# Attention of a hybrid trunk: V as the stationary operand in two column halves, another order of query tiles, the recurrent output scaled on VectorE, output weights loaded in two groups

## The edit

V becomes the stationary operand, 128x64, and a transposed block of 128x128 streams through it. The differential head writes PSUM partitions 0 to 63 and the latent head of the same tile writes partitions 64 to 127, in alternation, so that each pair of matmuls holds the two column halves of the array. The result is the transposed output, so for each head pair ScalarE copies it (128x1024) from PSUM to SBUF, TensorE transposes it back in eight blocks, and VectorE scales it from there in four pieces. The tiles run from 0 to 7 in one head pair and from 7 to 0 in the next, with the differential and the latent unit of one tile side by side. Score maps of up to 512 columns take one PSUM bank instead of two. GpSimd's four operations on the recurrent output become two on VectorE, among the first units of attention. Four of the eight output weight blocks are loaded one head pair earlier, and the splitting of all eight is spread over units 72 to 94 of the 96. Two idle matmuls are issued after the first scores and two ahead of the last turn.

```diff
-DIFF_TILES = [7, 0, 6, 1, 5, 2, 4, 3]
-MLA_TILES = [0, 7, 1, 6, 2, 5, 3, 4]
-UNITS = [unit for p in range(DH) for d, m in zip(DIFF_TILES, MLA_TILES) for unit in ((0, p, d), (1, p, m))]
+UNITS = [(kind, p, i if p % 2 == 0 else T - 1 - i) for p in range(DH) for i in range(T) for kind in range(2)]
 NU = len(UNITS)
 PAIR = NU // DH
 
 
+WO_AT = {4: 72, 5: 74, 6: 76, 7: 78, 0: 87, 1: 89, 2: 93, 3: 94}
+WO_ORDER = sorted(WO_AT, key=WO_AT.get)
+WO_OF = {u: k for k, u in WO_AT.items()}
...
+def number_turns():
+
+    order, after = [], []
+    for u in range(NU):
+        if u > PAIR and u % PAIR == 3:
+            order += [("o", 2 * (u // PAIR) - 2 + half) for half in range(2)]
+        order += [("p", CHUNKS_BEFORE[u] + k) for k in range(len(chunks_of(u)))]
+        after.append(len(order))
+    order += [("o", 2 * DH - 2 + half) for half in range(2)]
+    return order, {k: n for n, k in enumerate(order)}, after
+
+
+TURNS, TURN, TURNED = number_turns()
+
+
+def place_scores():
+
+    places, holder, b = [], {}, 0
+    for s, n in enumerate(UNITS[u][2] + 1 for u in range(NU) for _ in range(maps_of(u))):
+        size = 1 if n <= 4 else 2
+        b += (b % size)
+        b %= 4
+        banks = range(b, b + size)
+        places.append((b, max([holder[k] + 1 for k in banks if k in holder], default=0)))
+        for k in banks:
+            holder[k] = s
+        b = (b + size) % 4
+    return places
+
+
+PLACES = place_scores()
...
-        WO_HI = [76, 80, 84, 88, 92, 48, 52, 96]
+        WO_HI = [92, 48, 52, 96, 76, 80, 84, 88]
...
-                sp.wait_ge(pe_s, MAPS_BEFORE[PAIR * (DH - 1)])
-                src = a["rows"][bass.ds(l, 1), R_G2:R_G2 + KC, :].rearrange("o r p -> o (r p)")
-                sp.dma_start(g2row, src.to_broadcast([P, D])).then_inc(s_wr, 16)
-                for k in range(KC):
+                def load_out(k):
+
                     src = w_out[bass.ds(l, 1), k * P:k * P + P, :].rearrange("o p c -> (o p) c")
                     sp.dma_start(w_out_sb[k][:, 0, :], src).then_inc(s_wout, 16)
+
+                for k in range(4, KC):
+                    load_out(k)
+                sp.wait_ge(pe_s, MAPS_BEFORE[PAIR * (DH - 1)])
+                for k in range(4):
+                    load_out(k)
 
                 sp.wait_ge(pe_s, MAPS_BEFORE[NU - 1])
...
-                pool.wait_ge(l_dv, L_INV)
-                for f in range(2):
-                    nc.gpsimd.tensor_tensor(yl[:, f, :], yl[:, f, :], l_t3[:, 0, :], ALU.mult).then_inc(pl_yl, 1)
-                for f in range(2):
-                    pool.wait_ge(pl_yl, f + 1)
-                    nc.gpsimd.tensor_scalar(yl[:, f, :], yl[:, f, :], prm[:, R_LOUT + f:R_LOUT + f + 1], None,
-                                            ALU.mult).then_inc(pl_yl, 1)
...
+                def copy_o(p):
+
+                    act.wait_ge(pe_v, PAIRED_BEFORE[T * (p + 1)])
+                    if p >= 1:
+                        act.wait_ge(pe_t, TURN["o", 2 * p - 1] + 1)
+                    A(oT, PS[:, 6 * 512:8 * 512], ACT.Copy).then_inc(a_oc, 1)
 
                 def square_o(h):
...
+                    if u % PAIR == 1 and u > 1:
+                        copy_o(u // PAIR - 1)
                     p_out(u)
-                    j = u - PAIR * (DH - 1) - 7
-                    if 0 <= j < KC:
-                        if j == 0:
-                            act.wait_ge(s_wout, 16 * KC)
-                        if WO_HI[j] in (52, 96):
-                            act.wait_ge(pe_s, MAPS_BEFORE[NU])
-                        A(wo_hi[j].bitcast(F32R), w_out_sb[j], ACT.Copy).then_inc(a_wh, 1)
-                    if u % PAIR in (3, 5) and u >= PAIR:
-                        square_o(2 * (u // PAIR) - 2 + (u % PAIR == 5))
-                act.wait_ge(pe_v, CHUNKS_BEFORE[NU])
+                    if u in WO_OF:
+                        k = WO_OF[u]
+                        act.wait_ge(s_wout, 64 if k >= 4 else 128)
+                        act.wait_ge(pe_s, MAPS_BEFORE[NU if k in (2, 3) else PAIR * (DH - 1) if k < 2 else PAIR * (DH - 2)])
+                        A(wo_hi[k].bitcast(F32R), w_out_sb[k], ACT.Copy).then_inc(a_wh, 1)
+                    if u % PAIR in (6, 9) and u >= PAIR:
+                        square_o(2 * (u // PAIR) - 2 + (u % PAIR == 9))
...
+                        if u >= 6 - 2 * kind:
+                            dve.wait_ge(pe_t, TURNED[u - 6 + 2 * kind])
+                        o = PLACES[s][0] * 512
+                        V.tensor_tensor_reduce(Pm[k][:, 0:nk], PS[:, o:o + nk],
...
                 def o_out(h):
 
-                    p, kind = h // 2, h % 2
-                    dve.wait_ge(pe_v, CHUNKS_BEFORE[PAIR * (p + 1) - 1 + kind])
-                    o = 64 * (p + DH * kind)
-                    chain[0] += 1
-                    V.memset(tmp1, 0.0).then_inc(dv_ch, 1)
-                    dve.wait_ge(dv_ch, chain[0])
-                    V.tensor_tensor(O[:, :, o:o + 64], bank(6 + kind).rearrange("p (t d) -> p t d", t=T),
-                                    spread(rinv[:, 2 * kind + p % 2, :, 0], 2, [P, T, 64]), ALU.mult).then_inc(dv_o, 1)
+                    p, half = h // 2, h % 2
+                    n = TURN["o", h]
+                    dve.wait_ge(pe_t, n + 1)
+                    if half == 0:
+                        chain[0] += 1
+                        V.memset(tmp1, 0.0).then_inc(dv_ch, 1)
+                        dve.wait_ge(dv_ch, chain[0])
+                    for kind in range(2):
+                        o, lo = 64 * (p + DH * kind), 4 * (half ^ kind)
+                        ins = V.tensor_tensor(O[:, lo:lo + 4, o:o + 64],
+                                              bank(4 + n % 2).rearrange("p (t d) -> p t d", t=4)[:, :, 64 * kind:64 * kind + 64],
+                                              spread(rinv[:, 2 * kind + p % 2, lo:lo + 4, 0], 2, [P, 4, 64]), ALU.mult)
+                    ins.then_inc(dv_o, 1)
...
+                def scale_lru(f):
+
+                    V.scalar_tensor_tensor(yl[:, f, :], yl[:, f, :], prm[:, R_LOUT + f:R_LOUT + f + 1], l_t3[:, 0, :],
+                                           ALU.mult, ALU.mult).then_inc(dv_yl, 1)
...
-                dve.wait_ge(pl_yl, 4)
                 dve.wait_ge(s_bias, 32)
+                dve.wait_ge(l_dv, L_INV)
                 for u in range(AHEAD):
                     bias_maps(u)
                 combine(0)
                 for u in range(NU):
                     p, r = u // PAIR, u % PAIR
-                    if p >= 1 and r in (1, 2):
-                        o_out(2 * p - 3 + r)
+                    if p >= 1 and r == 3:
+                        o_out(2 * p - 2)
+                        o_out(2 * p - 1)
                     if u + AHEAD < NU:
                         bias_maps(u + AHEAD)
                     if u + 1 < NU:
                         combine(u + 1)
-                    if p >= 1 and r in (4, 6):
-                        sum_o(2 * p - 2 + (r == 6))
-                    if p >= 1 and r == 8:
+                    if u in (8, 10):
+                        scale_lru(u // 2 - 4)
+                    if p >= 1 and r in (8, 11):
+                        sum_o(2 * p - 2 + (r == 11))
+                    if p >= 1 and r == 13:
                         scale_o(p - 1)
-                    j = u - PAIR * (DH - 1) - 8
-                    if 0 <= j < KC:
-                        dve.wait_ge(a_wh, NWI + j + 1)
-                        V.tensor_tensor(wo_lo[j].bitcast(F32R), w_out_sb[j], wo_hi[j], ALU.subtract).then_inc(dv_wl, 1)
+                    if u - 1 in WO_OF:
+                        k = WO_OF[u - 1]
+                        dve.wait_ge(a_wh, NWI + WO_ORDER.index(k) + 1)
+                        V.tensor_tensor(wo_lo[k].bitcast(F32R), w_out_sb[k], wo_hi[k], ALU.subtract).then_inc(dv_wl, 1)
...
+                def turn_o(p):
+
+                    for half in range(2):
+                        b = turned(TURN["o", 2 * p + half])
+                        for k in range(4):
+                            o = (4 * half + k) * P
+                            ins = TR(bank(b, k * P, k * P + P), oT[:, o:o + P], ident)
+                        ins.then_inc(pe_t, 1)
+
+                def pv(v):
+                    p, i = UNITS[2 * v][1], UNITS[2 * v][2]
+                    if v % T == 0 and p >= 1:
+                        pe.wait_ge(a_oc, p)
+                    for c, (lo, hi) in enumerate(chunks_of(2 * v)):
+                        r, s = CHUNKS_BEFORE[2 * v] + c, CHUNKS_BEFORE[2 * v + 1] + c
+                        pe.wait_ge(a_pt, s + 1)
+                        o = (i % 4) * P
                         for k in range(lo, hi):
-                            v = Vm[:, k, n, :] if kind else Vd[:, k, n * DVD:(n + 1) * DVD]
-                            ins = MM(bank(6 + kind, 64 * i, 64 * i + 64), PT[r % 4][:, (k - lo) * P:(k - lo) * P + P],
-                                     v, start=(k == 0), stop=(k == i))
```

(126 more changed lines are left out.)

## The program it belongs to

```python
# RG-LRU
return rms_norm(y.astype(u.dtype), out_g)
...
# differential attention, for each block of 128 queries; kv_end is the end of the block
s = jnp.einsum('bqhmd,bkhmd->bmhqk', q[:, q0:q1], k[:, :kv_end]).astype(f32) * scale + bias
p = jax.nn.softmax(s, axis=-1)
p_diff = p[:, 0] - lam * p[:, 1]
return jnp.einsum('bhqk,bkhd->bqhd', p_diff.astype(v.dtype), v[:, :kv_end])
...
# latent attention
s = jnp.einsum('bqhd,bkhd->bhqk', q[:, q0:q1], k[:, :kv_end]).astype(jnp.float32) * scale
p = jax.nn.softmax(jnp.where(allowed, s, -jnp.inf), axis=-1)
return jnp.einsum('bhqk,bkhd->bqhd', p.astype(v.dtype), v[:, :kv_end])
...
x = x + jnp.concatenate([y_lru, y_diff, y_mla], axis=-1) @ w_out[l]
```

## Where the time went without the edit

| | |
|---|---|
| time, median of 3 runs | 2064.55 us (2064.23 to 2065.88) |
| the profiled execution: its time, its span | 2063.05 us, 2061.1 us |
| PE busy | 1924.8 us (93%) |
| VectorE (DVE) busy | 1328.4 us (64%) |
| ScalarE (ACT) busy | 1086.5 us (53%) |
| GpSimd (POOL) busy | 370.4 us (18%) |
| granted TensorE clock, mean | 0.969 of full speed |

### Its profile

One profiled execution on the slowest core, in us unless ns is written; L12 is line 12 of the kernel. 1 busy time (PEld: TensorE's weight loads), 2 busy tenths in 40 slices (PEclk: granted clock), 3 DMA queues, 4 the chain that ended last, 5 costly groups with the idle time before them and its releaser, 6 DMA issues.

```text
span 2061.1 us, 29345 instructions
## 1 busy us (share of the span) xinstructions
PE 1924.8 (93%) x9946; PEld 1493.8 (72%) x9946; DVE 1328.4 (64%) x2591; ACT 1086.5 (53%) x2014; POOL 370.4 (18%) x326
## 2 busy tenths in 40 slices
PE   7999989999999999999489999899999999999991
PEld 4689658888787777776347896588887877777770
DVE  2566668888555766666355566688885658666664
ACT  3435358788211666666333444587881126666660
POOL 1000250000001233333120003400000012333330
PEclk9999989999999999999789999899999999999996
DMA  6023201213125999998640232021122269999978
GB/s 258 31 92 127 62 0 32 62 32 113 62 102 200 378 347 361 368 368 306 262 171 31 96 123 62 1 49 45 32 113 81 104 254 361 356 368 368 365 253 325
DMA packets 118608, 366.87 MB, mean 178 GB/s; under 512 B 19178, under 2 KB 27988, under 8 KB 118484
## 3 DMA queue, kind: packets, MB, share of 16 engines
q1 hardware_dynamic: 98900, 327.50, 44.7%
q0 software_dynamic: 18432, 33.60, 4.3%
q10 hardware_dynamic: 1152, 4.19, 0.5%
HBM read 323.28 MB, written 75.50 MB: 193 GB/s over the span
## 4 chain that ended last, share of the span: by engine, by line
PE 83%; DVE 7%; issue 3%; DMA 2%; ACT 2%; POOL 2%; PEldq 0%; ACTq 0%; SPq 0%; another core or an unknown queue 0%; POOLq 0%; DVEq 0%
PE PS L2184 16%; PE PS L1864 12%; PE PS L2205 10%; PE PS L2138 9%; PE PS L2030 7%; PE PS L2004 7%; PE PS L1832 5%; PE PS L2017 4%; PE PS L2169 3%; DVE mem L1433 1%; DMA mem<-in_exp_w 1%; PE PS L1948 1%; PE PS L1810 1%; PE PS L2084 1%; PE PS L1824 1%
## 5 line engine op out<-in xcount | busy, mean ns | idle before, releaser
L1697 DVE TENSOR_TENSOR w_up_low<-mem,w_up_high 128x2048 fp32r<-128x2048 f32 x128 | 287.6, 2289 | 195.5 <-ACT w_up_high L1062 195.4
L981 ACT ACTIVATE mem<-mem 128x1024 f32<-128x1024 f32 (+7 forms) x288 | 221.1, 770 | 85.4 <-DVE mem L1433 85.3
L1433 DVE CUSTOM_DVE_ANT_0 mem<-PS,mem 128x1024 f32<-128x1024 f32 (+7 forms) x288 | 210.6, 755 | 71.6 <-PE PS L2004 57.4
L1062 ACT ACTIVATE w_up_high<-mem 128x2048 fp32r<-128x2048 f32 x128 | 237.5, 1906 | 27.1 <-DMA mem<-in_exp_w 27.0
L2205 PE MATMUL PS<-mem 128*128 128x512 f32 x512 | 232.0, 596 | 2.5 <-ACT mem L1081 2.5
L2030 PEld LDWEIGHTS PS<-mem 128*128 128x128 f32 x1728 | 216.8, 192 | 21.8 <-issue 10.6
L671 POOL TENSOR_SCALAR mem<-mem 128x1 f32<-128x1 f32 (+3 forms) x90 | 22.2, 246 | 1145.1 <-ACT mem L926 401.6
L2184 PE MATMUL PS<-w_up_high,rows_high 128*128 128x512 f32 x512 | 223.0, 436 | 0.6 <-DVE rows_low L1705 0.5
L2030 PE MATMUL PS<-mem 128*128 128x64 f32 x1728 | 215.4, 270 | 0.0
L2184 PE MATMUL PS<-w_up_high,rows_low 128*128 128x512 f32 x512 | 200.2, 391 | 0.0
L2184 PE MATMUL PS<-w_up_low,rows_high 128*128 128x512 f32 x512 | 199.4, 389 | 0.0
(11 more groups left out here) (283 smaller groups left out, 3654.5 us busy)
## 6 DMA issues: line engine op xcount, KB each, us to landing
mem<-in_exp_w SPq DMA_DIRECT2D x192, 1024.0 KB, 15.3
mem<-y_rows SPq DMA_DIRECT2D x32, 512.0 KB, 7.8
mem<-in_w_in SPq DMA_DIRECT2D x6, 1536.0 KB, 7.0
k_stack<-qk_parts SPq DMA_DIRECT2D x36, 256.0 KB, 4.3
q_stack<-qk_parts SPq DMA_DIRECT2D x36, 256.0 KB, 6.4
out<-mem SPq DMA_DIRECT2D x2, 4096.0 KB, 15.0
mem<-in_w_out SPq DMA_DIRECT2D x16, 512.0 KB, 8.0
mem<-out SPq DMA_DIRECT2D x16, 512.0 KB, 4.3
```

The source lines that it names most:

```text
L981: A(v, v, ACT.Exp, bias=mxs[:, k:k + 1], scale=-1.0, accum_out=sums[:, k:k + 1]).then_inc(a_exp, 1)
L1062: A(w_up_hi[b % 2][c].bitcast(F32R), w_up[b % 4][c], ACT.Copy).then_inc(m_wh, 1)
L1433: V.tensor_tensor_reduce(Pm[u % NPM][m][:, 0:nk], PS[:, (s % 2) * 1024:(s % 2) * 1024 + nk], (mask if kind else dist)[:, SEQ - nk:SEQ], -1 ...
L1697: V.tensor_tensor(w_up_lo[b % 4][c].bitcast(F32R), w_up[b % 4][c], w_up_hi[b % 2][c], ALU.subtract).then_inc(m_wl, 1)
```

## On the chip

The edit hardly moved the run time (-0.17%).

The kernel takes 2060.94 us (2058.8 to 2062.94, 15 runs) against 2064.23 us (2062.49 to 2066.55, 15 runs) before: a ratio of 0.9983, 95% interval 0.9976 to 0.9990. It is 3.3 us faster where 48 were forecast.

The account below looks back on a forecast made before the run. TensorE was taken to set attention's pace, then three engines within 2 us of each other, near 33 us a pair. Per layer 19 + 3 + 6 - 4 = 24 us, 48 in all: 2016 us, between 1992 and 2046.

Parts of the forecast that it names:

- the forecast's own mechanism: Attention's product with V: two column halves side by side cut it from 15.6 to 7.8 us a pair, 19 us a layer.
- TensorE sets the pace before the change, and the two halves run side by side: Attention: TensorE busy 24.99 of 25 us; with halves overlapping, each record still costs about 0.108 us, an estimate.
- The rival named in the forecast: Attention: halves do not overlap, turn and stalls add about 3 us a pair; about 2086 us; chance of slower 0.07.
- A head pair falls from 36.2 to 33 us: Attention head pair: TensorE falls to about 29.3 us, VectorE makes 31.1; the pair settles near 33, 3.2 less.
- the bunched small tiles: Within a head pair: with three engines within 2 us of each other and small tiles bunched, it settles near 33 us.
- The output's copy and eight transposes fit into ScalarE's and TensorE's load: End of a head pair: ScalarE's 128x1024 copy adds 1.15 us, TensorE's eight transposes about 0.9 us.
- 2 us at the end of each layer: End of attention: the extra copy and turn perhaps cost 2 us per layer.
- Spreading the output weights gains 3 us a layer: Last head pair: VectorE was full with output weights, 14.67 of 15 us; spreading them gives 3 us more.
- The start gains 6 us a layer, less 2 for the two operations on VectorE: Start of attention: without VectorE's 5.50 us wait for GpSimd's normalization, 6 us gained; scaling on VectorE costs perhaps 2.
- the sum: Per layer: 19 for pairs, 3 for weights, 6 for the start, minus 4 for added work: 24 us, 48 in all.

## Looking back

### Why the prediction was wrong

The forecast was 2016 us, 48 faster, from one column half beside the other; the kernel measured 2060.94, 3.3 faster. **The main cause: the column halves did save their time, 44 us, but the detour that they force on the output took 27 us of it back, and the rearrangement that came with them (both heads of a tile side by side in a new order, with the score banks, the weights and four idle matmuls) cost another 24.** The kernels that show it, in us: 2063 before; 2054 with only the recurrent output moved to VectorE; 2078 with the rearrangement too, but the old product and no detour; 2034 with the halves put in, still without the detour; 2061 with the detour, the kernel after. The steps are -9, +24, -44, +27, good to a few us, as the runs of one kernel differ by up to about 8. The 24 are measured with the old product, and the parts of the rearrangement were not separated. A head pair without output weights shows the same: 36.2 us before, 38.7 with the rearrangement, 34.2 with the halves, 36.2 with the detour. That the kernel came out faster at all, as forecast, is luck by the forecast's own mechanism: the start's 9 us outweigh a net loss of 6 to 7 from halves, detour and rearrangement.

Point by point:

- *TensorE sets the pace before the change, and the two halves run side by side.* Right. Both heads' matmuls start at the same instant, 395.55 us, and the next pair 0.10 us on, so two heads cost what one did. By the Trainium skill, page "TensorE: Matmul & The Clock Gate", section "Part 3: Packing small matmuls — row/col tiling", matmuls in different column groups run concurrently; the trace agrees. The rival named in the forecast, 2086 us, had two parts. That the halves would not overlap did not occur; that the turn and stalls would add some 3 us a pair did, if the 27 and 24 us are spread over twelve pairs (4.2 each).
- *A head pair falls from 36.2 to 33 us.* Wrong, and this is the step that decides: it stayed at 36.2. The forecast took the busy times of the three engines over a pair, 29 to 31 us each, as the floor and allowed 2 us on top. The product's own busy time did fall, from 17.9 to 9.6 us a pair, but TensorE's as a whole fell from 36.1 to 33.1 and not to 29.3, and TensorE then stood for 3.1 us of each pair. VectorE, 29.8, and ScalarE, 30.5, were close to what was counted. By the runs the rearrangement costs 2.5 us a pair and the detour 2.0, where the forecast had 2 for the bunched small tiles and put the detour into engines with room. That the limits alternate within a pair is seen in places (with the product in its old form TensorE was busy 25.00 of 25 us where tiles are large, with VectorE at 16.57), but it is not shown to be the cause. Setting large against small tiles again, with both heads of a tile side by side, measured 2083.64 us, with TensorE standing for VectorE's combination and ScalarE's copies. What order would bring the pair to 33 us stays open.
- *The output's copy and eight transposes fit into ScalarE's and TensorE's load.* Wrong in size. They were charged 1.15 and 0.9 us a pair to engines taken to have room, and 2 us at the end of each layer; leaving both out took 27 us off, 2.0 us from a pair. In the trace VectorE, which works in order, stood up to 2.25 us at a boundary for the turned output, 9.4 us at five boundaries. Moving the scaling behind the next bias step cut that wait to 0.5 us and gave back 7.8 us of the 27. Where the other 19 come from is not shown; the detour's load on three engines that wait for each other is the likely place. At a layer's end, from the last combination of a differential unit to the projection, the two layers took 17.8 and 16.2 us with the detour and 15.9 each without; the mean granted clock of these stretches was 0.90 and 1.00 against 0.79, so the detour's price there is not isolated. By the Trainium skill, page "TensorEngine Tiling (Array Packing)", section "PSUM Bottleneck", tiling speeds TensorE and not the emptying of PSUM, so that after a fourfold speedup the copy may become the bottleneck. Here the halves are twofold and the extra copy takes 1.01 us a pair; no run shows the copy alone to be the bottleneck.
- *Spreading the output weights gains 3 us a layer.* Not borne out. In the first layer the pair of units 64 to 79, whose tiles rise, took 40.7 us from its first combination to the next pair's (431.57 to 472.23) with splitting in it, against 37.9 for the rising pair without (359.4 to 397.3). The last pair took 35.0 us from its first combination to its last, against 32.0 for the falling pair two ahead of it. Before, the last pair took only 0.8 us more than the one ahead of it up to its last combination (34.5 against 33.7), and 15.0 us from there to the projection. The forecast read the 15 us in which VectorE was at 14.67 as the price of the whole pair, but the splitting began only at 501.3 us, near its end. No run changed the weights alone, so their share of the 24 us is not isolated.
- *The start gains 6 us a layer, less 2 for the two operations on VectorE.* Right in size, partly by luck. From VectorE's last step that reads PSUM ahead of attention to the first bias step, 10.67 us became 4.22 in the first layer (284.52 to 295.19 before, 282.97 to 287.19 after) and 10.67 became 4.23 in the second. The forecast counted the wait for GpSimd as gone; a wait of 2.35 us for the first scores took the place of 5.50, and the other 3.3 us come from two operations of VectorE that had been slowed beside GpSimd. The rest of the 8.0 us in the first layer, 1.6, was there before GpSimd's operations began. With the recurrent output moved alone the kernel measured 9.1 us less for both layers, where 8 were counted.
- *Not in the sum at all:* from the last expert to the end the kernel takes 43.0 us where it took 40.6. The stage is the same code; in five of the six experiments it took 41.2 to 43.8 us, so the kernel before has the shortest of them, and why was not settled. TensorE's clock is no rival for the main loss: the mean granted clock was 0.969 before and 0.972 after. The idle matmuls were not run alone.

### What to carry to other kernels

Before counting a saving on the limiting engine, ask what the engines will wait for once none of them is full: here three engines with 33.1, 30.5 and 29.8 us of busy time took 36.2 us a pair, and the largest of three averages was no forecast. Read busy times stretch by stretch, and measure the rearrangement that comes with a layout by itself, with the old product still in place: here it cost 24 us. A layout that halves a product but turns its output needs the way back priced as a chain, copy, turn and scaling, that an in-order engine waits for, and not as busy time added to three averages: 27 us here. When a change has several parts, the cheapest one alone can be worth more than the whole: here the recurrent output on VectorE, 2054 us, against 2061.

### What the hardware showed beyond that

While GpSimd's four operations on the recurrent output ran, VectorE's own small operations became slow. In order of time in the kernel before:

```profile
285.37 1.84 DVE L1391 TENSOR_TENSOR mem<-mem 128x384 f32<-128x384 f32 x1
287.25 2.28 DVE L1393 TENSOR_TENSOR mem<-mem 128x96 f32<-128x96 f32 x1
289.45 0.24 DVE L1394 TENSOR_TENSOR mem<-mem 128x96 f32<-128x96 f32 x1
```

In the kernel after the first two of these take 0.56 and 0.26 us, so they make 3.3 us of the first layer's earlier start. GpSimd's first two operations took 4.96 us from 284.45, half of it each by an estimate, and VectorE's two ended about when they did, at 287.2 and 289.5; the third, 0.24 us beside GpSimd's next operation from 289.40 us, was not slowed. By the Trainium skill, page "SBUF — State Buffer", section "Summary: rules for kernel authors", a VectorE operation with two SBUF inputs and a GpSimd operation that reads SBUF get in each other's way, and the second of the two to start waits until the first is done. The first two rows agree with it; the third, which also has two SBUF inputs, does not by these times, which are rough for GpSimd.
